# Attention logits of two heads groups in 64x64 tiles of the array, four heads in one step

### Which function is being tuned?

```python
q = rms_norm(q.reshape(B, S, A_HEADS, HEAD_DIM), g_q)
k = rms_norm(k.reshape(B, S, A_HEADS, HEAD_DIM), g_k)
...
s = jnp.einsum('bqhd,bqkhd->bhqk', q_blk, k_sel).astype(jnp.float32) * scale   # branch A
...
s = jnp.einsum('bqhd,bkhd->bhqk', q, k).astype(jnp.float32) * (HEAD_DIM ** -0.5)   # branch M
```

### What does the change do?

The logits of two units of A (units 3 and 4, events S.3 and S.4), and of both units of M (S.6 and S.7), are computed in one event: four products of 64x64, one in each quarter of the array, into two banks. The third unit of A is two products of 64x64 on the diagonal. The queries are laid out so that the zero blocks are gone. The keys are written in the order of heads that the quarters need by the VectorE operations that scale them, now to a tile of their own (`ka_pairs`, `km_pairs`). A small tile (`kn_sq`) moves to other memory, two waits with it, and the lists of events of all engines are in another order.

```diff
-            ins = transpose(bank[:, tile(t)], ka[:, t, ROPE + HD + P * j:ROPE + HD + P * j + P])
+            ins = transpose(bank[:, tile(t)], ka_pairs[:, t, P * j:P * j + P])
...
-            ins = nc.tensor.matmul(bank[:, :], qamT[:, j, :], kaT[:, j, :], start=True, stop=True)
-        if branch == "M":
...
-            ins = nc.tensor.matmul(bank[:, 0:NMEM], qamT[:, AP_ + j, :], kmT[:, j, :], start=True, stop=True)
+        if branch == "A" and j == AP_ - 1:
+            for rows in (LOW, HIGH):
+                ins = nc.tensor.matmul(bank[rows, :], qamT[rows, 1, rows], kaT[rows, j, :], start=True, stop=True,
+                                       tile_position=(rows.start, rows.start))
+        elif branch != "B":
+            next_bank = wait_free(pe, ("S", u + 1))
+            q, kT = (qamT[:, 0, :], kaT) if branch == "A" else (qamT[:, 2, :], kmT)
+            for d_rows, dst in ((LOW, bank), (HIGH, next_bank)):
+                for n, rows in ((0, LOW), (1, HIGH)):
+                    ins = nc.tensor.matmul(dst[rows, 0:KEYS[branch]], q[d_rows, rows], kT[d_rows, n, :], start=True, stop=True,
+                                           tile_position=(d_rows.start, rows.start))
+                if d_rows == LOW:
+                    ins.then_inc(filled(event), 1)
+            event = ("S", u + 1)
...
 # ka_scale, VectorE: four operations of 128x384 in place before
-        for t in range(NT):
-            k = ka[:, t, ROPE + HD:].rearrange("p (h d) -> p h d", h=AH)
-            r = ka_root[:, AH * t:AH * t + AH].unsqueeze(2).broadcast_to([P, AH, HD])
-            ins = nc.vector.tensor_tensor(k, k, r, ALU.mult)
+        r = ka_root[:, :].rearrange("p (t h) -> p t h", t=NT).unsqueeze(3)
+        for n in range(2):
+            ins = nc.vector.tensor_tensor(
+                ka_pairs[:, :, 0:4 * HD].rearrange("p t (j n d) -> p t n j d", n=2, d=HD)[:, :, n, :, :],
+                ka[:, :, ROPE + HD:ROPE + 5 * HD].rearrange("p t (n j d) -> p t n j d", n=2, d=HD)[:, :, n, :, :],
+                r[:, :, 2 * n:2 * n + 2, :].broadcast_to([P, NT, 2, HD]), ALU.mult)
+        ins = nc.vector.tensor_tensor(
+            ka_pairs[:, :, 4 * HD:].rearrange("p t (h d) -> p t h d", d=HD),
+            ka[:, :, ROPE + 5 * HD:].rearrange("p t (h d) -> p t h d", d=HD),
+            r[:, :, 4:6, :].broadcast_to([P, NT, 2, HD]), ALU.mult)
...
 # the chunk loads that take over the memory of x_sq
-                eng.wait_ge(kss_ready, NT)
+                wait_filled(eng, ("ka_T", AP_ - 1))
...
 # the end of TensorE's list
-        ... b_q_T.0 ka_T.2 p.32.0 p.32.1 p.33.0 p.33.1 p.34.0 p.34.1 p.35.1 p.35.0 S.0 S.1 p.24.0 p.25.0 p.26.0 T.0
-        p.36.0 q_T.0 T.1 p.37.0 p.36.1 S.2 PV.0 PV.1 p.27.0 p.28.0 p.29.0 p.30.0 p.31.0 T.2 p.37.1 S.3 p.38.1 p.38.0
-        PV.2 p.39.0 p.39.1 S.4 y.0 T.3 S.5 p.40.0 PV.3 p.41.0 T.4 T.5 km_T.0 PV.4 PV.5 S.6 S.7 p.42.0 y.1 T.6 T.7 p.43.0
-        PV.6 PV.7 p.44.0 y.2 p.45.0 p.46.0 p.47.0
+        ... p.32.0 p.32.1 p.33.0 p.33.1 p.34.0 b_q_T.0 p.35.0 p.34.1 S.0 S.1 p.24.0 p.25.0 S.2 p.26.0 p.27.0 T.0
+        p.35.1 q_T.0 T.1 p.36.0 p.37.0 p.36.1 PV.0 p.28.0 p.29.0 PV.1 p.30.0 p.31.0 S.3 T.2 p.37.1 p.38.0 p.39.0 p.38.1
+        p.39.1 PV.2 S.5 y.0 T.3 p.40.0 PV.3 T.4 T.5 PV.4 km_T.0 PV.5 S.6 p.41.0 p.42.0 y.1 T.6 T.7 p.43.0 PV.6 PV.7
+        p.44.0 y.2 p.45.0 p.46.0 p.47.0
```

More of the change, by code:

```diff
@@ L88 @@
     LOADS: """
[L89 to L93, removed]
@@ L94 @@
-        weights.31 weights.40 weights.41 weights.42 weights.43 weights.44 weights.45 weights.46 weights.47
+        x.0 row.0 x.1 row.1 ka.1 x.2 row.2 ka.2 x.3 row.3 row.4 own.0 ka.3 keys_own.0 x_own.0 ka.4 row.5 row.6 x.4
+        keys_own.1 keys_own.2 ka.5 ka.6 x.5 x.6 x.7 keys_own.3 keys_own.4 tab.0 row.7 keys_own.5 ka.7 keys_own.6
+        keys_own.7 u_split.0 weights.16 gain_rows.0 weights.17 weights.18 inadm.0 weights.19 weights.20 weights.21
+        weights.22 u_split.1 weights.23 weights.32 weights.33 weights.24 mem.0 weights.34 weights.40 weights.35
@@ L95 @@
+        weights.25 mask.0 weights.36 weights.37 mem_sum.0 weights.38 weights.26 weights.27 weights.39 weights.28
+        weights.29 weights.30 weights.31 weights.41 weights.42 weights.43 weights.44 weights.45 weights.46 weights.47
     """,
     GPSIMD: """
-        weights.8 weights.9 weights.10 weights.11 weights.12 weights.13 weights.14 own_sum.0 x_sum.0 weights.15
-        weights.16 weights.17 c_sum.0 weights.19 ka_sums.0 cq_sum.0 k_sums.0 weights.20 clear.0 weights.21 k_sums.1
-        k_sums.2 weights.22 k_sums.3 b_q_sum.0 weights.23 weights.32 weights.33 weights.34 weights.35 weights.36
@@ L100 @@
-        weights.37 q_sum.0 weights.38 weights.39 distances.0 mem_sum.0 distances.1 distances.2 km_sums.0
+        weights.8 weights.9 weights.10 weights.11 weights.12 weights.13 weights.14 own_sum.0 weights.15 x_sum.0
+        weights.16 weights.17 c_sum.0 weights.19 ka_sums.0 cq_sum.0 k_sums.0 weights.20 weights.21 weights.22 k_sums.1
+        k_sums.2 k_sums.3 b_q_sum.0 weights.23 weights.32 weights.33 q_sum.0 weights.34 weights.35 clear.0 weights.36
+        weights.37 weights.38 weights.39 distances.0 mem_sum.0 distances.1 distances.2 km_sums.0
@@ L101 @@
     """,
     SCALAR: """
[L103 to L111, removed]
+        ka.0 tables.0 x.0 weights.8 sq.0 x.1 weights.9 x.2 weights.10 sq.1 weights.11 sq.2 x.3 x.4 weights.12 weights.13
@@ new lines @@
+        sq.3 x.5 sq.4 weights.14 x.6 sq.5 sq.6 own_sum.0 x.7 sq.7 weights.15 evac_q_idx.0 u_split.0 evac_ckv.0 q_idx_T.0
+        weights.16 evac_ka.0 evac_ka.1 sq_ka.0 sq_ka.1 weights.17 evac_ka.2 evac_ka.3 weights.18 sq_ka.2 sq_ka.3 cq_T.0
+        weights.19 kidx_T.0 sq_cq.0 rel.0 rel.1 rel.2 rel.3 kn.0 vb.0 b_q.0 weights.20 weights.21 sq_b_q.0 weights.22
+        kn.1 vb.1 kn.2 vb.2 mem.0 kn.3 evac_qam.0 vb.3 mem.1 ka_T.0 ka_T.1 weights.23 weights.32 b_T.0 b_T.1 sq_qam.0
+        weights.33 b_T.2 b_T.3 b_T.4 evac_va.0 evac_va.1 weights.34 b_T.5 evac_va.2 weights.35 mem.2 ka_T.2 evac_va.3
@@ L112 @@
+        b_q_T.0 S.0 S.1 weights.36 weights.37 weights.38 T.0 mem.3 q_T.0 weights.39 T.1 S.2 mem_sum.0 gates.0 T.2 S.3
+        evac_mem.0 evac_mem.1 km_squares.0 km_squares.1 yT.0 T.3 S.4 S.5 T.4 T.5 km_T.0 S.6 S.7 yT.1 T.6 T.7 yT.2
     """,
     VECTOR: """
-        x.0 x.1 x.2 add.1 x.3 x.4 own_scale.0 add.2 add.3 x.5 x.6 add.4 add.5 x.7 add.6 add.7 x_sum.0 own_sum.0
-        q_idx_T.0 gains.0 u_split.0 evac_ckv.0 c_sum.0 weights.18 kidx_twice.0 inadm.0 ka_sums.0 kidx_T.0 cq_T.0
+        x.0 x.1 x.2 own_scale.0 x.3 add.1 x.4 add.2 add.3 x.5 add.4 add.5 add.6 x.6 add.7 own_sum.0 x.7 x_sum.0
@@ L116 @@
+        u_split.0 c_sum.0 q_idx_T.0 gains.0 evac_ckv.0 inadm.0 kidx_twice.0 weights.18 ka_sums.0 cq_T.0 kidx_T.0
         kr_rotate.0 rel.0 rel.1 rel.2 cq_sum.0 rel.3 ka_scale.0 k_sums.0 b_q_n.0 score.0 b_q_squares.0 topk.0 k_sums.1
-        topk.1 k_sums.2 k_scale.0 k_scale.1 k_sums.3 topk.2 k_scale.2 topk.3 k_scale.3 topk.4 q_sum.0 topk.5 topk.6
-        mem.0 mem.1 topk.7 topk.8 topk.9 mem.2 S.0 S.1 topk.10 topk.11 topk.12 topk.13 topk.14 S.2 topk.15 distances.0
-        mem.3 S.3 scale_gates.0 y.0 S.4 km_sums.0 S.5 km_scale.0 scale_gates.1 y.1 S.6 S.7 scale_gates.2 y.2 out.0 out.1
+        topk.1 topk.2 k_sums.2 k_scale.0 k_scale.1 k_sums.3 k_scale.2 topk.3 k_scale.3 mem.0 topk.4 topk.5 q_sum.0
@@ L120 @@
+        topk.6 mem.1 topk.7 topk.8 topk.9 mem.2 S.0 S.1 topk.10 topk.11 topk.12 topk.13 S.2 topk.14 topk.15 distances.0
+        mem.3 S.3 scale_gates.0 S.4 y.0 km_sums.0 S.5 km_scale.0 scale_gates.1 y.1 S.6 S.7 scale_gates.2 y.2 out.0 out.1
     """,
     TENSOR: """
-        p.8.2 p.8.1 p.0.0 p.1.0 p.9.2 p.9.1 p.10.1 p.10.2 p.11.1 p.11.2 p.2.0 p.8.0 p.9.0 p.10.0 p.3.0 p.12.1 p.4.0
-        p.5.0 p.12.2 p.13.1 p.13.2 own_sum.0 x_sum.0 p.14.1 p.6.0 p.11.0 p.12.0 p.13.0 p.14.0 p.15.0 p.7.0 p.14.2
@@ L129 @@
-        PV.2 p.39.0 p.39.1 S.4 y.0 T.3 S.5 p.40.0 PV.3 p.41.0 T.4 T.5 km_T.0 PV.4 PV.5 S.6 S.7 p.42.0 y.1 T.6 T.7 p.43.0
-        PV.6 PV.7 p.44.0 y.2 p.45.0 p.46.0 p.47.0
+        p.8.1 p.8.2 p.9.1 p.9.2 p.10.1 p.0.0 p.1.0 p.10.2 p.11.2 p.11.1 p.2.0 p.8.0 p.9.0 p.10.0 p.3.0 p.12.2 p.12.1
+        p.4.0 p.13.2 p.13.1 p.5.0 p.6.0 p.14.1 own_sum.0 x_sum.0 p.11.0 p.12.0 p.13.0 p.14.0 p.15.0 p.7.0 q_idx_T.0
+        p.15.1 p.14.2 c_sum.0 p.15.2 p.16.0 p.17.0 p.18.0 cq_T.0 p.16.1 kidx_T.0 p.16.2 p.17.1 p.17.2 rel.0 rel.1 p.19.0
@@ new lines @@
+        rel.2 rel.3 p.18.1 cq_sum.0 b_kv.0 p.20.0 p.21.0 b_q.0 p.18.2 score.0 p.19.2 b_kv.1 p.19.1 b_kv.2 p.20.1 b_kv.3
+        p.21.1 p.22.0 p.23.0 ka_T.0 p.20.2 ka_T.1 p.21.2 p.22.1 b_T.0 b_T.1 p.22.2 b_T.2 b_T.3 p.23.1 b_T.4 b_T.5 p.23.2
+        ka_T.2 p.32.0 p.32.1 p.33.0 p.33.1 p.34.0 b_q_T.0 p.35.0 p.34.1 S.0 S.1 p.24.0 p.25.0 S.2 p.26.0 p.27.0 T.0
+        p.35.1 q_T.0 T.1 p.36.0 p.37.0 p.36.1 PV.0 p.28.0 p.29.0 PV.1 p.30.0 p.31.0 S.3 T.2 p.37.1 p.38.0 p.39.0 p.38.1
+        p.39.1 PV.2 S.5 y.0 T.3 p.40.0 PV.3 T.4 T.5 PV.4 km_T.0 PV.5 S.6 p.41.0 p.42.0 y.1 T.6 T.7 p.43.0 PV.6 PV.7
```

(46 more changed lines are left out.)

### Where does the old version spend its time?

The page is one execution under the profiler, slowest core; times in us unless marked ns, Lnnn a source line. Parts: engine busy times, 40 slices in busy tenths (PEclk is TensorE's granted clock), DMA queues, the critical chain, the costliest instruction groups (busy, mean ns, idle before and its releaser), DMA issues.

```text
span 125.4 us, 2183 instructions; the slowest of 8 cores (124.4 to 125.4 us)
## 1 busy us (share of the span) xinstructions
PE 119.5 (95%) x721; PEld 84.9 (68%) x721; DVE 76.5 (61%) x166; ACT 73.9 (59%) x148; POOL 59.5 (47%) x70
## 2 busy tenths in 40 slices
PE   5979999999999999999999999999999999999980
PEld 2428887588847869686898899984465366675650
DVE  1211884098000785977899899992999965735320
ACT  4274830875028993447279876990889199764300
POOL 0044820543760398924989987250588291400000
PEclk9999999999999999999999999999999999999999
DMA  3999999999999994992768039289999999900002
GB/s 87 169 270 278 307 320 278 273 371 290 297 319 311 357 289 160 259 225 96 206 163 199 22 92 241 88 265 188 326 284 283 291 346 344 247 35 0 5 0 84
DMA packets 11262, 27.18 MB, mean 217 GB/s; under 512 B 1393, under 2 KB 3825, under 8 KB 11121
## 3 DMA queue, kind: packets, MB, share of 16 engines
q1 hardware_dynamic: 10802, 26.69, 72.5%
q10 hardware_dynamic: 448, 0.34, 1.1%
HBM read 26.76 MB, written 0.26 MB: 215 GB/s over the span
## 4 chain that ended last, share of the span: by engine, by line
PE 88%; DMA 5%; DVE 2%; POOL 1%; issue 1%; ACT 1%; ACTq 0%; DVEq 0%; POOLq 0%
PE bank L1133 19%; PE bank L1142 13%; PE bank L1145 13%; PE bank L1143 13%; PE bank L1109 9%; DMA w_raw<-in_w 5%; PE bank L1357 3%; PE bank L1322 2%; PE bank L1329 2%; PE bank L1152 2%; PE bank L1156 1%; PE bank L1154 1%; PE bank L1227 1%; POOL w_lo L600 1%; PE bank L1229 1%; PE bank L1228 1%
## 5 line engine op out<-in xcount | busy, mean ns | idle before, releaser
L600 POOL TENSOR_TENSOR w_lo<-w_raw,w_hi 128x608 fp32r<-128x608 f32 (+2 forms) x23 | 30.1, 1318 | 35.5 <-ACT w_hi L663 35.3
L1142 PE MATMUL bank<-w_hi,hT_hi 128*128 128x480 f32 (+1 forms) x64 | 24.4, 381 | 0.0
L1145 PE MATMUL bank<-w_lo,hT_hi 128*128 128x480 f32 (+1 forms) x64 | 23.1, 361 | 0.8 <-POOL w_lo L600 0.8
L1143 PE MATMUL bank<-w_hi,hT_lo 128*128 128x480 f32 (+1 forms) x64 | 22.9, 358 | 0.0
L663 ACT ACTIVATE w_hi<-w_raw 128x608 fp32r<-128x608 f32 (+2 forms) x24 | 14.7, 620 | 12.2 <-PE bank L1133 9.7
L866 DVE SCALAR_TENSOR_TENSOR hT_lo<-xT_raw,gain,hT_hi 128x512 fp32r<-128x512 f32 x8 | 8.5, 1067 | 14.6 <-ACT hT_hi L663 14.6
L1145 PEld LDWEIGHTS bank<-w_lo,hT_hi 128*128 128x128 f32 x64 | 12.0, 188 | 2.3 <-POOL w_lo L600 1.4
L1142 PEld LDWEIGHTS bank<-w_hi,hT_hi 128*128 128x128 f32 x64 | 12.0, 188 | 2.2 <-issue 1.3
L1143 PEld LDWEIGHTS bank<-w_hi,hT_lo 128*128 128x128 f32 x64 | 12.1, 189 | 1.2 <-issue 0.2
L1004 DVE MAX8 top<-score 128x8 f32<-128x512 f32 x16 | 11.0, 689 | 0.2
L1133 PE MATMUL bank<-w_raw,own_raw 128*64 128x392 f32 (+1 forms) x64 | 10.9, 472 | 0.0
(11 more groups left out here) (207 smaller groups left out, 242.2 us busy)
## 6 DMA issues: line engine op xcount, KB each, us to landing
w_raw<-in_w SPq DMA_DIRECT2D x16, 512.0 KB, 10.0
w_raw<-in_w SPq DMA_DIRECT2D x8, 388.0 KB, 10.1
xT_raw<-in_xT SPq DMA_DIRECT2D x8, 256.0 KB, 7.4
w_raw<-in_w SPq DMA_DIRECT2D x8, 256.0 KB, 5.0
w_raw<-in_w SPq DMA_DIRECT2D x7, 192.0 KB, 8.1
memT_raw<-in_memT SPq DMA_DIRECT2D x1, 1024.0 KB, 7.5
home_uq<-in_w SPq DMA_DIRECT2D x2, 512.0 KB, 4.9
home_kidx<-in_w SPq DMA_DIRECT2D x2, 512.0 KB, 5.8
```

The source lines that it names most:

```text
L600: nc.gpsimd.tensor_tensor(lo_of(c), raw_of(c), hi_of(c).bitcast(F32), ALU.subtract).then_inc(lo_pool_ready, 1)
L1142: nc.tensor.matmul(bank, t_hi[:, k, tile(t)], hi[:, cols], start=(k == 0), stop=False)
L1143: nc.tensor.matmul(bank, t_lo[:, k, tile(t)], hi[:, cols], start=False, stop=False)
L1145: return closes(key, nc.tensor.matmul(bank, t_hi[:, k, tile(t)], lo[:, cols], start=False, stop=(k == KC - 1)))
```

### How long did it take before?

| | us |
|---|---|
| time, median of 3 (127.51 to 127.74) | 127.56 |
| the profiled execution, its own time | 127.23 |
| its span, first to last instruction, slowest core | 125.4 |
| spans of the 8 cores | 124.4 to 125.4 |
| TensorE (PE) busy | 119.5 (95%) |
| its weight loads (PEld) | 84.9 (68%) |
| VectorE (DVE) busy | 76.5 (61%) |
| ScalarE (ACT) busy | 73.9 (59%) |
| GpSimd (POOL) busy | 59.5 (47%) |

### Faster or slower?

New time over old: 1.0196, so slower.

| | before | after |
|---|---|---|
| median of 5 runs, us | 127.56 (126.91 to 127.74) | 130.09 (129.31 to 130.35) |
| ratio, 95% interval | | 1.0196 (1.0164 to 1.0227) |
| spans of the 8 cores, profiled execution, us | 124.4 to 125.4 | 124.1 to 128.5 |
| TensorE busy, slowest core, us | 119.5 | 119.1 |
| DVE, ACT, POOL busy, us | 76.5, 73.9, 59.5 | 75.1, 74.0, 59.1 |

What follows compares the result with a forecast made beforehand. The prediction took TensorE to bound the kernel (busy 119.5 of 125.4 us). Its terms, 1.3 - 0.3 + 0.2, gave about 1.2 us saved, all in the last 30 us: likeliest 126.4 us, range 125.7 to 127.3.

Steps and rivals of the forecast that it cites:

- A product taken off its list shortens the end, unless another engine's result comes too late: Whole kernel: TensorE is busy 119.5 of 125.4 us and the chain of waits runs almost wholly over it from 6 us.
- the new order: Behind S.6: two output chunks instead of one cover 0.25 us idle before y.1 and part of 0.42 us issue, say 0.2 us.
- the changed loads and the later release of one weight buffer: Weight loads, in the slower case only: they make TensorE wait, giving about 127.9 us.
- its way to the other side: Logits: quarters sharing columns take two turns, nothing is won, and loads make TensorE wait; about 127.9 us; chance of slower 0.09.
- four quarters of the array run together: Logits of A: if quarters run together as two halves do, S.3 and S.4 together cost 0.86 us, not 1.72.
- two 64-column products side by side: Logits of B: four 64-column products took 1.87 us, so two side by side cost what one alone costs, about 0.9 us.
- The saving of 1.3 us less 0.3 us for changes of shape: TensorE: A's logits and half the memory logits' 1.05 us save 1.3 us; shape changes and load joins add 0.3 us.
- The third pair of A: Logits of A, event S.5: forecast to stay at about 0.86 us.
- The later load of chunk 26: Weight loads: the forecast does not name chunk 26; it says only that changed loads make TensorE wait, in its 127.9 us case.

### Why was the prediction wrong?

The prediction was 126.4 us (125.7 to 127.3), faster; measured was 130.09 us against 127.56 us, slower by 2.0%. The saving that it priced was there, though smaller at the end; what decided the time, the order of the loads, stood at nothing in its sum.

- **The main cause: one early load.** The change moved the load of chunk 40, the first of the eight weight chunks of the output projection, forward by fourteen places in the list of loads. Eight weight buffers go round in the order of the loads, so chunk 40 kept one from 72 us or earlier until its products at 109.3 us, the load of chunk 43 could not leave until they were done, and 44 to 47 stood behind it in the same queue. The last load left at 113.45 us, took 10.4 us, and TensorE waited 1.54 us for it with only one chunk to go. With that one entry put back, the kernel came from 1.0196 to 1.0039 of the time before (1.0115 by the median of all its ten runs); with that one entry moved in the kernel before, this became slower by 1.8 us, ratio 1.0139 (1.0087 to 1.0191).
- **The step that failed.** "A product taken off its list shortens the end, unless another engine's result comes too late", with the new order entered as a gain of 0.2 us. The result that came too late was a load. The order of loads was never set against the eight buffers, though both lists and the rule for the buffers were at hand. The forecast did name the changed loads and the later release of one weight buffer, but only in its way to the other side, tied to quarters that do not run together, and at 127.9 us; the quarters did run together, the loads made TensorE wait all the same, and the time lay 2.2 us beyond.
- **That four quarters of the array run together: right.** The forecast took 0.86 us for two pairs of heads of A in place of 1.72, from two 64-column products side by side. Measured were 1.02 us for the four. "Different tiles can execute LdWeights and Matmul in parallel", says the Trainium skill (TensorEngine Tiling (Array Packing), Tiling Modes, Key Properties), and this case's trace agrees: eight records of 64x512 in 1.02 us, where two records of 128x512 take 0.86 us.
- **The saving of 1.3 us less 0.3 us for changes of shape: about right on TensorE's list, about twice too large at the end.** The four quarters save 0.70 us and the memory logits 0.45 us, and the first 128x128 product behind the quarters takes 0.20 us more: about 0.95 us. The third pair of A, which the forecast put at 0.86 us, took 1.00 us before and after. With the products changed and all lists of before, the stretch from the first product of the memory rows to the memory logits shrank by 0.5 us (33.3 to 32.8 us), and the rest of the way to the end not at all: the memory logits' 0.45 us came back as a longer wait for the exponentials, 0.70 us in place of 0.25 us.
- **The gain of 0.2 us from the order behind the memory logits: not found.** With the changed lists that wait is gone, but one of 0.31 us for the transposed memory keys stands ahead of the memory logits. From the first product of the memory rows to the end a core that waits for no load takes 45.2 us, 0.3 us more than the fastest with the same products and the lists of before (44.9 us).
- **The later load of chunk 26: named as a risk only.** The tile for the new key layout was placed over the memory into which chunk 26, one of the gates' weight chunks, is loaded. With the products alone changed, that load left at 80 us in place of 72 us, the queue moved 6 GB/s in place of 123 GB/s from 75 to 80 us, and the time was 1.0042 (0.9999 to 1.0085) of that before; with the tile moved elsewhere it was 0.9980 (0.9953 to 1.0007). The whole change, with the later part of the list of loads as before and that tile moved, measured 0.9965 (0.9944 to 0.9985).
- What stays open: how the 2.5 us divide between chunk 40 and the other moves in the list of loads. Together they are 2.2 us (with the whole later part of the list put back: ratio 1.0019); chunk 40 alone is 1.0 to 2.0 us, by which runs are counted. The other moves are those of the gates' chunks and the memory rows: one core of the changed kernel waited 1.6 us for a gates' chunk and for no output chunk, and spanned 127.2 us.

### What carries over to other kernels?

A list of loads with a ring of buffers is read with the ring: for each load, find the one that many places ahead and ask when its last use is. A chunk loaded early and used late holds back every load behind it, and the average does not show that: the main DMA queue was busy for 72.5% of the span before and 70.0% after. When a new tile is laid over old memory, the cost is not only the space: look at which transfer was to go there next, and whether its start moves. And a product made shorter in front of a wait for its own exponential gives nothing back unless other work fills the gap.

### What did the runs show of the hardware?

- Four 64x64 products of float32 with 512 columns, one per quarter, two banks: 1.02 us on the chain of waits, against 1.72 us for the two 128x128 products that they replace. Two such products on the diagonal alone took 1.00 us, as the one 128x128 product in that place before; the two other quarters are nearly free. The first 128x128 product behind the four quarters took 0.43 us in place of 0.23 us.
- The same late burst cost the cores differently. In the changed kernel, core 2 issued its last five loads from 107.8 us on, moved 329 and 388 GB/s from 109 to 115 us, waited for no load and spanned 124.1 us; core 5 issued them from 110.4 us on, moved 218 and 224 GB/s from 112 to 118 us and spanned 128.5 us. Core 2 first, then core 5 (stretch, busy us and instructions of PE, PEld, DVE, ACT and POOL, granted clock, DMA share, GB/s):

```profile
109.00:112.00 3.00, 2.61 (x44) 2.08 (x48) 0.94 (x4) 1.91 (x4) 0.00 (x0) 1.00 0.92 329
112.00:115.00 3.00, 3.00 (x30) 1.73 (x30) 1.93 (x8) 1.41 (x5) 0.00 (x0) 1.00 1.07 388
```

```profile
112.00:115.00 3.00, 2.69 (x47) 1.80 (x45) 0.93 (x3) 1.48 (x3) 0.00 (x0) 1.00 0.75 218
115.00:118.00 3.00, 3.00 (x29) 1.91 (x27) 1.54 (x6) 1.75 (x6) 0.00 (x0) 1.00 0.93 224
```

The granted clock was 1.00 in all four rows, so TensorE's clock has no part in it. The Trainium skill (HBM Reference, Specifications (TRN2)) states that the two cores of a pair share the bandwidth of their memory, about 358 GB/s each; no run here isolates a pair, and the slow core's 218 to 224 GB/s lie well below that share. Why core 5 was slower stays open. What is shown is that a load needed within 10 us of its issue arrived in time on some cores and not on others, and the time is that of the slowest.
